# Stick-breaking scores moved behind the gate tile, beside the value products of earlier pairs

## What was changed

TensorE makes the scores of a stick-breaking pair after the step's gate tile instead of before it, behind the value products that fall on the same step. The value products of all stick-breaking pairs but the last come five steps after their second unit instead of four, which puts them on the step of the latent pair's values: at steps 8, 14 and 20 two pairs of values and one pair of scores are in one run. VectorE's copy and absolute value of the pair's first unit (`unit_top`), and ScalarE's exponential and logarithm on them (`unit_exps`), move to the end of the same step's list; those of the second unit stay where they were.

```diff
 def steps_to_values(u):
-    return 4 if UNITS[u][0] == BREAK else 3
+    if UNITS[u][0] != BREAK:
+        return 3
+    return 4 if u // 2 == LAST_BREAK // 2 else 5
+
+def first_break(u):
+    return UNITS[u][0] == BREAK and UNITS[u][1] % 2 == 0
...
                 for s in range(NUNIT + 3):
                     if s < NUNIT:
-                        unit_scores(s)
+                        if UNITS[s][0] != BREAK:
+                            unit_scores(s)
                         gate_logits(s)
-                    for u in (s - 4, s - 3):
+                    for u in (s - 5, s - 4, s - 3):
                         if 0 <= u < NUNIT and u % 2 and u + steps_to_values(u) == s:
                             pair_values(u - 1)
+                    if s < NUNIT and UNITS[s][0] == BREAK:
+                        unit_scores(s)
                     if 0 <= s - 2 < NUNIT:
                         unit_turn(s - 2)
...
-                    for u in (s - 5, s - 4):
+                    for u in (s - 6, s - 5, s - 4):
                         if 0 <= u < NUNIT and u % 2 and u + steps_to_values(u) + 1 == s:
                             pair_high(u)
                     if 0 <= s - 3 < NUNIT:
                         unit_weights(s - 3)
-                    if s < NUNIT:
+                    if s < NUNIT and not first_break(s):
                         unit_exps(s)
                     if s <= NUNIT:
                         weight_high(LH_GATE + 2 * s + (3 if s < NUNIT else 2))
                     if 0 <= s - 2 < NUNIT:
                         unit_copy(s - 2)
+                    if s < NUNIT and first_break(s):
+                        unit_exps(s)
...
-                    if s < NUNIT:
+                    if s < NUNIT and not first_break(s):
                         unit_top(s)
                     if s < NUNIT:
                         weight_low(LH_GATE + 2 * s + 2)
                     if 0 <= s - 2 < NUNIT:
                         softplus_low(s - 2)
-                    for u in (s - 5, s - 4):
+                    for u in (s - 6, s - 5, s - 4):
                         if 0 <= u < NUNIT and u % 2 and u + steps_to_values(u) + 1 == s:
                             take_pair(u)
                     if 0 <= s - 1 < NUNIT:
                         unit_mid(s - 1)
                     if s <= NUNIT:
                         weight_low(LH_GATE + 2 * s + (3 if s < NUNIT else 2))
+                    if s < NUNIT and first_break(s):
+                        unit_top(s)
```

## The computation

```python
def stick_breaking_attention(q, k, v):
    ...
        mask = kpos[None, :] < qpos[:, None]
        z = jnp.einsum('bhqd,bhkd->bhqk', qb, k, preferred_element_type=jnp.float32) * scale
        log_beta = jax.nn.log_sigmoid(z)
        log_keep = jnp.where(mask, jax.nn.log_sigmoid(-z), 0.0)
        suffix = lax.cumsum(log_keep, axis=3, reverse=True) - log_keep
        a = jnp.where(mask, jnp.exp(log_beta + suffix), 0.0)
        return jnp.einsum('bhqk,bhkd->bhqd', a.astype(v.dtype), v)
...
        g = jax.nn.sigmoid(gate_logit.astype(jnp.float32)).astype(x.dtype).reshape(b, s, N_BRANCH, d)
        merged = (g[:, :, 0] * (y_fox @ w_o_fox[l])
                  + g[:, :, 1] * (y_mla @ w_o_mla[l])
                  + g[:, :, 2] * (y_sb @ w_o_sb[l]))
```

## Where the time went without the edit

| | us |
|---|---|
| median of three runs (lowest, highest) | 1938.88 (1938.79, 1939.22) |
| the profiled execution | 1938.83 |
| its span | 1937.1 |
| TensorE products busy | 1916.3 (99% of the span) |
| VectorE busy | 1489.0 (77%) |
| ScalarE busy | 1137.2 (59%) |
| gate products, start to start, in the first layer's steps | 0.12 |

### Profiler output for the unedited kernel

How to read it: one execution, slowest core, us unless ns; L and a number is a source line. 1 busy time by engine, 2 the same in 40 slices (tenths; PEclk the granted TensorE clock), 3 DMA queues, 4 the chain that set the end, 5 groups by cost and what they waited for, 6 DMA issues and landing times.

```text
span 1937.1 us, 39715 instructions
## 1 busy us (share of the span) xinstructions
PE 1916.3 (99%) x13200; PEld 1761.6 (91%) x13200; DVE 1489.0 (77%) x3635; ACT 1137.2 (59%) x2370; POOL 233.5 (12%) x262
## 2 busy tenths in 40 slices
PE   9999999999999999999999999999999999999998
PEld 8779999999888899999989899999999989999997
DVE  6757698888778878888887488878887558787675
ACT  6544666999444444444466576654447567764444
POOL 1000496666000000000000000010000000010000
PEclk9999999999999999999999999999999999999999
DMA  8536555444666587777755533566665553455552
GB/s 308 185 100 225 200 174 171 145 143 145 243 236 212 193 310 287 282 280 284 280 200 203 199 129 120 170 233 246 242 240 174 187 182 121 132 182 183 188 184 97
DMA packets 109455, 388.23 MB, mean 200 GB/s; under 512 B 12160, under 2 KB 16528, under 8 KB 108304
## 3 DMA queue, kind: packets, MB, share of 16 engines
q1 hardware_dynamic: 95040, 335.40, 50.3%
q10 hardware_dynamic: 8096, 28.70, 4.3%
q0 software_dynamic: 6192, 22.55, 3.1%
HBM read 379.76 MB, written 6.82 MB: 200 GB/s over the span
## 4 chain that ended last, share of the span: by engine, by line
PE 89%; DVE 7%; DVEq 1%; issue 1%; ACT 1%; DMA 0%; ACTq 0%; SPq 0%
PE bank L754 16%; PE bank L762 16%; PE bank L759 16%; PE bank L1002 8%; PE bank L1005 8%; PE bank L1008 8%; PE bank L1069 3%; PE bank L899 1%; PE bank L1214 1%; PE bank L1263 1%; DVE arena L2312 1%; DVE arena L2305 1%; PE bank L1163 1%; PE bank L1160 1%; PE bank L1157 1%
## 5 line engine op out<-in xcount | busy, mean ns | idle before, releaser
L1445 ACT ACTIVATE part_hi<-ring 128x512 fp32r<-128x512 f32 x1124 | 693.3, 626 | 395.5 <-PE bank L759 223.6
L2094 DVE TENSOR_TENSOR part_lo<-ring,part_hi 128x512 fp32r<-128x512 f32 (+1 forms) x764 | 505.5, 684 | 176.5 <-ACT part_hi L1445 165.4
L754 PE MATMUL bank<-u_hi,part_hi 128*128 128x256 f32 (+1 forms) x1888 | 545.6, 289 | 4.8 <-POOL part_lo L1999 3.4
L762 PE MATMUL bank<-u_hi,part_lo 128*128 128x256 f32 (+1 forms) x1888 | 530.0, 281 | 0.0
L759 PE MATMUL bank<-u_lo,part_hi 128*128 128x256 f32 x1808 | 506.2, 280 | 0.0
L754 PEld LDWEIGHTS bank<-u_hi,part_hi 128*128 128x128 f32 (+1 forms) x1888 | 354.9, 188 | 13.1 <-POOL part_lo L1999 4.6
L762 PEld LDWEIGHTS bank<-u_hi,part_lo 128*128 128x128 f32 (+1 forms) x1888 | 357.1, 189 | 0.0
L759 PEld LDWEIGHTS bank<-u_lo,part_hi 128*128 128x128 f32 x1808 | 340.0, 188 | 3.1
L1002 PE MATMUL bank<-part_hi,w_hi 128*128 128x512 f32 x688 | 269.4, 392 | 0.4 <-DVE w_lo L2412 0.2
L1005 PE MATMUL bank<-part_hi,w_lo 128*128 128x512 f32 x688 | 268.2, 390 | 0.0
L1008 PE MATMUL bank<-part_lo,w_hi 128*128 128x512 f32 x688 | 267.9, 389 | 0.0
(11 more groups left out here) (335 smaller groups left out, 2918.3 us busy)
## 6 DMA issues: line engine op xcount, KB each, us to landing
ring<-stream_dram SPq DMA_DIRECT2D x606, 512.0 KB, 3.4
arena<-ada_dram ACTq DMA_DIRECT2D x54, 512.0 KB, 4.6
arena<-ada_dram POOLq DMA_DIRECT2D x42, 512.0 KB, 4.9
acts_kept<-act SPq DMA_DIRECT2D x32, 128.0 KB, 3.5
arena<-acts_kept SPq DMA_DIRECT2D x4, 1024.0 KB, 6.0
xT<-x_dram SPq DMA_DIRECT2D x4, 256.0 KB, 5.4
arena<-mem_dram SPq DMA_DIRECT2D x1, 1024.0 KB, 9.0
arena<-keys_dram SPq DMA_DIRECT2D x1, 1024.0 KB, 8.7
```

The lines of the kernel that those rows point to most:

```text
L754: m = pe.matmul(o, hi, u(cc), start=first, stop=False)
L762: m = pe.matmul(o, lo, u(cc), start=False, stop=last)
L1445: act.activation(part_hi[:, h % 4, 0:width], ring[:, n % RING, (h % 2) * width:(h % 2 + 1) * width], ACT.Copy).then_inc(hi_ready, 1)
L2094: v.tensor_tensor(part_lo[:, h % 4, 0:width], ring[:, n % RING, (h % 2) * width:(h % 2 + 1) * width], part_hi[:, h % 4, 0:width], ALU.subt ...
```

## Timing with the edit

About level: a run takes 0.5% more time than it did.

The change made the kernel 0.5% slower: 1948.50 us (median of five runs, 1948.27 to 1949.03) against 1938.88 us, a ratio of 1.005 with a 95% interval of 1.0039 to 1.0061. The profiled execution took 1948.27 us with a span of 1946.6 us, 9.5 us over the span before.

What follows compares the result with a forecast made beforehand. The prediction took TensorE to bound the stage. From 1938.9 us it took 2.7 for joined runs and added 7 for waits on VectorE's late weight halves: about 1943 us, range 1936 to 1948.

Steps and rivals of the forecast that it cites:

- That TensorE bounds the stage: Stick-breaking stage: gate products follow each other every 0.12 us without weight stalls, so what TensorE saves or waits counts.
- The way to the other side: VectorE and ScalarE catch up within the step, TensorE never waits, only joined runs count: 1936.2 us; no chance of its own.
- The gain of the joined runs: Steps 8, 14, 20: three runs become one, saving 0.4 to 0.5 us, six times in two layers, about 2.7 us.
- The price of an edge: Entering a run on array halves costs 0.09 us over the cadence; each pair of edges about 0.2 us.
- VectorE's low part late by 1.7 us: Second half of gate tile 10: first-unit work slips VectorE's list 1.4 us, one more pair's outputs add 0.33.
- a stall of 1.4 after the slack of 0.3: Gate tile 10: TensorE waits for its second half, late by 1.7 us less 0.3 us of slack.
- the sum over the stalls: TensorE's waits for late weight halves over both layers: 3 to 10 us, likeliest 7.
- The second case: VectorE's 0.88 us hold before tile 10's first low part absorbs the slip, leaving the second half 0.5 us late.
- less to lose: Step 2, which has no extra pair of outputs, was said to lose less; no size given.

## Review

### Why the prediction was right in its mechanism and wrong in its size

Forecast was 1943 us, with a range of 1936 to 1948 and a chance of 0.47 that the change is slower by over 0.2%; measured was 1948.5 us, against 1938.9 before. The mechanism held, and the direction of the forecast time; the loss was 9.6 us where about 4 were forecast, and the time lies above the range.

**The main cause.** With the scores behind the gate tile, VectorE and ScalarE get the first unit of a stick-breaking pair just as the next step begins. Its copy, absolute value, exponential and logarithm then stand in their lists ahead of the weight halves of the tile after next. TensorE stops in the middle of that gate tile, once for each of the eight stick-breaking pairs of the two layers, waiting for VectorE's low part of the tile's second weight half: 9.1 us of idle time in the profile that the kernel before has none of. With the move of the scores alone, the value products left in place, the kernel took 1948.88 us against 1939.18, the whole loss. With the value products moved alone it took 1939.65, no change.

**That TensorE bounds the stage, so that a stall costs its full length: right.** The stops, counted by starts of products, come to 11.1 us, and the suffix-sum products of the stick-breaking units, which come late one step after each stop, to 1.3; less the 2.9 us that the joined runs gain, judged next, that is 9.5 us, where 9.6 were measured. The way to the other side that the prediction named, that VectorE and ScalarE catch up within the step and TensorE never waits (1936.2 us), did not come.

**The gain of the joined runs, 2.7 us: right.** At six steps two pairs of value products and one pair of scores now stand in one run on halves of the array, where there were three runs. From the start of the gate tile before them to that of the second tile after it the first of these steps took 8.90 us against 9.37, and the six saved 0.47 to 0.50 us each, 2.9 us in all, where 0.4 to 0.5 each was said. The price of an edge that this was built on, 0.09 us for going into a run and as much for coming out, held. The Trainium skill says in TensorEngine Tiling (Array Packing), Key Properties, that changing the tiling mode makes TensorE drain. The trace agrees that the edges of a run cost time: the first half-array product starts 0.21 us after a gate product where the cadence is 0.12. That a drain is what takes this time, no run here shows.

**VectorE's low part late by 1.7 us, and a stall of 1.4 after the slack of 0.3: right.** For the stops behind the later pairs the low part came 1.74 us later against its tile, and the stop cost 1.55 us, 0.1 of it because the product after a stop also starts 0.1 us late.

**The step that failed was the sum over the stalls.** The prediction priced a stall at 1.4 us, or at 0.5 us for the case that VectorE's idle time ahead of the first low part takes up the slip, and put the likeliest total at 7 us, between 3 and 10. The second case had been argued away in the sentence before, yet the 7 us lie between the two cases: six stalls at 1.4 us alone are 8.4. And the second case did not come: VectorE still idled 0.85 us there, because ScalarE's exponential moved ahead of the weight's high part and took the high part along. The loss before the gain of the joins was 12.4 us. Six stops at 1.55 are 9.3 us; to them come two stops after the first pair of each layer at 0.90, which were put down as "less to lose" without a number, and 0.15 to 0.21 us one step after each of the eight stops, 1.3 us in all, which the prediction does not have: the suffix-sum products wait for the same VectorE.

**How much was ScalarE's: the runs say over half.** With ScalarE's exponential and logarithm of the first unit moved behind the next step's first weight half and nothing else altered in the change, the loss fell from 9.6 to 2.3 us (1941.44 us), the six stops from 1.55 to 0.63 us, and the two after the first pairs vanished. The Trainium skill says in PSUM — Partial Sum Buffer, Engine vs sequencer instructions, that the queues of ScalarE and VectorE are strictly first in, first out. The traces agree: no weight half passed an exponential that stood ahead of it, and changing the place in the list alone gave 7.3 us back. The other part is VectorE's list: with two mask passes of the first unit left out as well, and the second weight half's high part put ahead of the second unit's exponentials, no wait for a weight half was left and the kernel took 1936.89 us.

Open stays whether an order of the two lists exists that does all the work, keeps the joined runs and has no stop: the only kernel with the joined runs and without such waits leaves out mask passes.

### What to carry to other kernels

Moving a producer later in its stream moves all that hangs on it in the other engines' lists; before paying for a join with a later start, count the consumers' work that falls between the new start and the next thing the bounding engine needs, on each engine of the chain. Slack at one wait (0.3 us here) says more than an engine's share of 77% or 59%. Where a range has two ends, one for each case of a condition, decide the condition from the list order instead of taking the middle.

### What the runs showed that was not expected

- The profile's idle time understates a stop of TensorE: 1.29 us of idle is 1.55 us by starts of products, since the records of products that overlap last 0.28 us at a cadence of 0.12, and the first product after the stop is followed at 0.22.
- Of the 0.47 us that a joined run saves, 0.30 come from joining the two value runs alone (9.07 us against 9.37 from tile 7's start to tile 9's). The scores give the rest: behind the value products they cost 0.84 us (tile 8's start to tile 9's is 5.62 us in the change, 4.78 with the values moved alone), and taken out from ahead of tile 8 they save 1.01 (tile 7's start to tile 8's is 3.28 against 4.29). With the values moved alone the gain turned into nothing, because the one more pair of outputs used up VectorE's slack.
